# Returning the expert groups' gated sums to the tokens: fp32 products, or a rounded part and a remainder in fp32r

**Trace summary.** How to read it: one execution, slowest core, us unless ns; L and a number is a source line. 1 busy time by engine, 2 the same in 40 slices (tenths; PEclk the granted TensorE clock), 3 DMA queues, 4 the chain that set the end, 5 groups by cost and what they waited for, 6 DMA issues and landing times.

```text
span 1449.0 us, 19176 instructions
## 1 busy us (share of the span) xinstructions
PE 1391.0 (96%) x7598; PEld 1122.3 (77%) x7598; DVE 1158.2 (80%) x1348; ACT 788.2 (54%) x767; POOL 107.0 (7%) x180
## 2 busy tenths in 40 slices
PE   3999999999999999999999999999999999999998
PEld 3979877787899977766578887778879998776654
DVE  7689789876788888889867887898668756799886
ACT  3567653345534466567656675434455435666673
POOL 2030011100011000000010400211000000000000
PEclk9999999999999999999999999999999999999999
DMA  9844369870678789899966532997417756999994
GB/s 348 258 146 147 115 219 315 282 259 1 251 292 303 259 290 342 312 334 375 338 183 199 166 126 87 335 288 266 157 40 280 243 193 232 319 343 352 351 359 162
DMA packets 174777, 357.46 MB, mean 247 GB/s; under 512 B 12316, under 2 KB 18704, under 8 KB 173664
## 3 DMA queue, kind: packets, MB, share of 16 engines
q1 hardware_dynamic: 161888, 310.91, 62.2%
q0 software_dynamic: 12800, 45.32, 9.0%
HBM read 355.16 MB, written 1.05 MB: 246 GB/s over the span
## 4 chain that ended last, share of the span: by engine, by line
PE 72%; DVE 15%; ACT 7%; issue 3%; DMA 2%; SPq 0%; DVEq 0%; ACTq 0%
PE bank L634 21%; PE bank L636 21%; PE bank L635 21%; DVE w_low L1770 7%; DVE ada_acc L1673 1%; PE bank L1146 1%; DMA ring<-in_ada_w 1%; PE bank L598 1%; ACT w_high_zu L1250 1%; ACT early_high L1250 1%; PE bank L767 1%; ACT w_high_xbc_sc L1225 1%; PE bank L1043 1%; DVE scratch L2368 1%; DMA PT<-in_ada_w 1%
## 5 line engine op out<-in xcount | busy, mean ns | idle before, releaser
L636 PE MATMUL bank<-h_high,w_low 128*128 128x256 f32 x864 | 243.1, 281 | 0.0
L1770 DVE TENSOR_TENSOR w_low<-ring,w_high_qk_score 128x2048 fp32r<-128x2048 f32 x72 | 164.7, 2287 | 35.9 <-ACT w_high_qk_score L1225 20.3
L1770 DVE TENSOR_TENSOR w_low<-ring,w_high_zu 128x2048 fp32r<-128x2048 f32 x66 | 151.1, 2289 | 45.6 <-ACT w_high_zu L1250 28.6
L635 PE MATMUL bank<-w_low,h_high 128*128 128x512 f32 (+2 forms) x480 | 182.3, 380 | 0.0
L1770 DVE TENSOR_TENSOR w_low<-ring,w_high_xbc_sc 128x2048 fp32r<-128x2048 f32 x68 | 155.6, 2288 | 27.9 <-ACT w_high_xbc_sc L1225 25.7
L636 PEld LDWEIGHTS bank<-h_high,w_low 128*128 128x128 f32 x864 | 162.8, 188 | 0.0
L635 PE MATMUL bank<-w_low,rows_high 128*128 128x512 f32 (+2 forms) x384 | 150.9, 393 | 0.0
L1225 ACT ACTIVATE w_high_zu<-ring 128x2048 fp32r<-128x2048 f32 x50 | 95.6, 1911 | 70.0 <-PE bank L636 68.5
L1225 ACT ACTIVATE w_high_xbc_sc<-ring 128x2048 fp32r<-128x2048 f32 x50 | 95.6, 1912 | 63.0 <-PE bank L636 59.1
L1225 ACT ACTIVATE w_high_qk_score<-ring 128x2048 fp32r<-128x2048 f32 x52 | 99.5, 1913 | 31.2 <-PE bank L636 29.0
L635 PEld LDWEIGHTS bank<-w_low,h_high 128*128 128x128 f32 x480 | 90.8, 189 | 18.6 <-issue 1.9
(11 more groups left out here) (475 smaller groups left out, 3695.4 us busy)
## 6 DMA issues: line engine op xcount, KB each, us to landing
ring<-in_w_in SPq DMA_DIRECT2D x64, 1024.0 KB, 5.1
ring<-in_exp_w_up SPq DMA_DIRECT2D x64, 1024.0 KB, 5.8
ring<-in_exp_w_down SPq DMA_DIRECT2D x64, 1024.0 KB, 5.2
ring<-in_exp_w_gate SPq DMA_DIRECT2D x62, 1024.0 KB, 5.4
ada_buf<-in_ada_w POOLq DMA_DIRECT2D x40, 512.0 KB, 6.7
PT<-in_ada_w POOLq DMA_DIRECT2D x40, 512.0 KB, 7.4
ring<-in_w_branch SPq DMA_DIRECT2D x12, 1024.0 KB, 5.3
ring<-in_w_out SPq DMA_DIRECT2D x8, 1024.0 KB, 6.6
```

What stands on the lines that cost most here:

```text
L635: mm(out_, lh, rl, start=False, stop=False, skip_group_check=True)
L636: return mm(out_, ll, rh, start=False, stop=stop, skip_group_check=True)
L1770: V.tensor_tensor(w_low[:, slot, :, cols], ring[:, slot, :, cols], high[:, :, cols], ALU.subtract).then_inc(w_split, 1)
```

**Old kernel.**

| what | value |
|---|---|
| median of 3 runs | 1455.17 us |
| span of the profiled execution | 1449.0 us |
| PE busy | 1391.0 us (96%) |
| DVE busy | 1158.2 us (80%) |
| ACT busy | 788.2 us (54%) |
| chain that ended last | PE 72%, DVE 15%, ACT 7%, issue 3%, DMA 2% |
| mean granted TensorE clock | 0.996 |
| L1146 (`send_back`), PE | 48 matmul records, 592 ns median |

**Task.**

```python
h = rms_norm(x, norm2_g[l]) * (1.0 + scale2) + shift2
x = x + gate2 * grouped_moe(h, ...)

def grouped_moe(h, router_w, router_bias, w_gate, w_up, w_down):
    ...                      # each token picks one of 4 groups, and 2 of the group's 4 experts
    out = jnp.zeros_like(t)
    for e in range(N_EXPERTS):                                   # 16
        hid = jax.nn.silu(t @ w_gate[e]) * (t @ w_up[e])         # 1024 -> 512
        out = out + combine[:, e:e + 1] * (hid @ w_down[e])      # 512 -> 1024
    return out.reshape(bsz, seq, dm)
```

**Patch.** The gated sums of groups 1 and 2 are split: ACT copies `group_sum` to a rounded `sum_high`, DVE subtracts to get `sum_low` in the place of `group_sum`, and each product of the return becomes two fp32r products, with the 0/1 matrix itself kept in fp32r for these groups. Group 3 keeps its single fp32 product. ACT's copy stands in its program of experts 9 and 13 between the rounding of the hidden rows and of the expert's second up unit (`u + 3`), after waits for `gate_sum` and for the dense sums' last addition to `x` (`add_gated`); DVE's subtraction stands behind its split of unit `u + 3`. The token returns wait for DVE's subtraction, the next group's down products still for `gate_sum`.

```diff
-        back = part_of("bd_qt", "back", next(words), [3, SEQ], F32)
+        at = next(words)
+        back = part_of("bd_qt", "back", at, [2, SEQ])
+        back_last = part_of("bd_qt", "back_last", at + 2 * SEQ, [SEQ], F32)
...
         group_sum = scratch[:, 0:D_MODEL]
+        sum_low = part_of("scratch", "sum_low", 0, [D_MODEL])
+        sum_high = part_of("scratch", "sum_high", D_MODEL, [D_MODEL])
...
                         if r > 1:
-                            pe.wait_ge(sum_ready, l * 4 + r - 1)
+                            pe.wait_ge(sum_made, l * 2 + r - 1)
...
                 def send_back(r, t, j, b):
 
-                    n = CAPS[r]
-                    mm(bank[:, b, :], back[0:n, r - 1, t * P:t * P + P], group_sum[0:n, j * W:j * W + W],
-                       start=True, stop=True).then_inc(back_in, 1)
+                    n, ts, js = CAPS[r], slice(t * P, t * P + P), slice(j * W, j * W + W)
+                    if r == EG - 1:
+                        last = mm(bank[:, b, :], back_last[0:n, ts], group_sum[0:n, js], start=True, stop=True)
+                    else:
+                        mm(bank[:, b, :], back[0:n, r - 1, ts], sum_high[0:n, js], start=True, stop=False,
+                           skip_group_check=True)
+                        last = mm(bank[:, b, :], back[0:n, r - 1, ts], sum_low[0:n, js], start=False, stop=True,
+                                  skip_group_check=True)
+                    last.then_inc(back_in, 1)
...
                     round_hidden(e - 1)
+                    if e > 2 * EPG and e % EPG == 1:
+                        n = CAPS[e // EPG - 1]
+                        act.wait_ge(dense_added, (l + 1) * TT)
+                        act.wait_ge(sum_made, l * 2 + e // EPG - 1)
+                        A(sum_high[0:n, :], group_sum[0:n, :], ACT.Copy).then_inc(sum_rounded, 1)
                     round_expert_unit(u + 3)
...
-                                    gate_bc[0:n, 1, c0:c1], ALU.mult).then_inc(sum_ready, 1)
+                                    gate_bc[0:n, 1, c0:c1], ALU.mult).then_inc(sum_ready if r == EG - 1 else sum_made, 1)
+
+                def split_sum(r):
+
+                    n = CAPS[r]
+                    dve.wait_ge(sum_rounded, l * 2 + r)
+                    V.tensor_tensor(sum_low[0:n, :], group_sum[0:n, :], sum_high[0:n, :], ALU.subtract).then_inc(sum_ready, 1)
...
                     split_expert(u + 3)
+                    if r > 1 and k == 1:
+                        split_sum(r - 1)
```

More of the change, by code:

```diff
@@ L364, in hybrid_trunk @@
         hidT_in, sum_ready = sem("hidT_in"), sem("sum_ready")
+        sum_made, sum_rounded = sem("sum_made"), sem("sum_rounded")
         back_in, back_used, dense_used, gate2_used = (
@@ L2535, in _ @@
                 b = job("back3")
-                V.tensor_copy(back[0:CAPS[3], 2, :], b[0:CAPS[3], 0:SEQ])
+                V.tensor_copy(back_last[0:CAPS[3], :], b[0:CAPS[3], 0:SEQ])
                 for r in (1, 2, 3):
```

**Estimate beforehand.** TensorE was taken to bound the kernel where the change acts: 1455.2 - 6.1 (cheaper products) + 10.2 (waits over two layers) = 1459.3 us, put at 1460 us for slow restarts, range 1453 to 1467 us.

**Effect.** Change in run time: +0.5%.

The changed kernel took 1462.2 us (median of 7 runs) against 1454.86 us for the kernel before in the same comparison. The ratio is 1.005 with a 95% interval of 1.0034 to 1.0067: it is slower, by about 7.3 us. The prediction had 1460 us.

What follows compares the result with a forecast made beforehand.

Steps and rivals of the forecast that it cites:

- The gain: Returns of the row groups: two fp32r passes replace single fp32 products, 0.76 us saved per tile, eight times, 6.1 us in all.
- The wait at expert 9: Copy waits for DVE's addition to x, delaying unit u + 3's rounding and remainder; TensorE stands about 3.0 us longer per layer.
- The wait at expert 13: Copy waits for the gated sum alone; copy, rounding and remainder end near 685.1, a new TensorE wait of about 2.1 us.
- DVE's subtraction of the sum costs nothing: Behind the held unit's remainder on DVE: the subtraction ends before TensorE is through that unit, so it adds 0 us.
- slow restarts of TensorE: After the new waits: allowance that raised the sum of 1459.3 us to the forecast 1460 us.
- strongest way to the other side: ACT and DVE get far enough ahead of TensorE to hide the copies; about 1449 us; faster by over 0.3% had chance 0.14.

**Why the prediction was right, and where its sum was off.**

**The cause.** One ACT copy of 1.06 us stands in front of a weight rounding that TensorE needs soon, and it waits for DVE. With the copy moved behind that rounding and all else of the change kept, the kernel took 1446.74 us (0.9949 of the kernel before); with the copy alone added to the kernel before, 1466.84 us (1.0098). So the products gain what they were meant to gain, about 6 us, and the copy's place loses more, about 14 us in waits and low clock: 1462.2 us against 1454.86 us.

**The gain, forecast at 6.1 us, was right.** It was summed as eight returns of 1.72 us that become four products of 0.24 us each. With the copy out of the way the stage of the row groups got 3.14 and 3.16 us shorter in the two layers, 6.3 us. The Trainium skill ("FP8 and Floating Point Precision", TensorE Precision Notes) says that a true fp32 product makes four passes through the array. The trace agrees roughly: 0.86 us for an fp32 product against 0.23 us for one fp32r product.

**The wait at expert 9, forecast at 3.0 us more, was right.** From the product before to the first product of the held unit the kernel before took 0.42 us in both layers, the changed one 3.44 and 3.43 us: 3.0 us more each time. The order of steps was as forecast: gated sum, addition to the tokens, copy, rounding, remainder, product. The copy took 1.06 us, not the 0.95 us estimated by halving a rounding of twice the size: by 1.06 us for 1024 elements and 1.91 us for 2048 about 0.2 us of it, an estimate, does not shrink with the size. The Trainium skill ("ScalarE: Activation LUTs", What ACT_TABLE_LOAD costs) gives 186 ns plus 0.833 ns per element for such an instruction, an estimate of 1039 ns for 1024 elements; the trace's 1059 ns agrees within 2%.

**The wait at expert 13, forecast at 2.1 us, was right.** There the copy waits for the gated sum alone, and the forecast's own times add up to 2.0 us. The same step went from 0.24 to 2.21 us in layer 0 and to 2.22 us in layer 1, 2.0 us more.

**That DVE's subtraction of the sum costs nothing was right.** With the copy moved, the four subtractions of 1.22 us are still there, and the step to the held unit's first product at expert 9 is 0.42 us, as in the kernel before.

**The step that was mis-sized: 0.7 us for slow restarts of TensorE.** After the 3 us waits TensorE did not just restart slowly; its granted clock fell to the 1.2 GHz level, 0.50 of full. In layer 0 fourteen steps took 5.99 us instead of 14 x 0.23 = 3.22 us, in layer 1 eight took 3.34 us instead of 1.84 us: 2.8 + 1.5 = 4.3 us in the profiled execution. The Trainium skill ("TensorE: Matmul & The Clock Gate", What's actually happening) says of the clock gate that "the default state is throttled, and activity releases the throttle". The trace agrees in part: in the stage of the change the level fell at a wait of 3.05 us and came back under products, but ahead of it, in the kernel before, it fell at 596.3 us behind 32 products of one column, with no wait.

With it the sum closes. Waits 2 x (3.0 + 2.0) = 10.0 us, low clock 4.3 us, products -6.3 us: 8.0 us. From ACT's rounding of the hidden rows at expert 9 to the layer's last additions the two layers took 4.6 + 3.3 = 7.9 us more in the profiled execution than in that of the kernel before, and the runs 7.3 us more. With the copy alone, the same waits and 1.6 us of low clock make 11.6 us, which is what its stage grew by. That the low clock comes at all, and for how long, differed from run to run (last section), so the 4.3 us is this execution's, not a constant of the change.

The clock of all runs gives a second reading. A product took 0.43 us at the level of 0.50 and 0.23 us at full clock, so a run loses about its length times what its mean granted clock lacks to 1, an estimate. The means were 0.9903 for the changed kernel, 0.9927 for the kernel before and 0.9940 with the copy behind the rounding, which makes 14.2, 10.6 and 8.7 us. By this the low clock costs the changed kernel 3.6 us more than the kernel before, and 10.0 + 3.6 - 6.3 is the measured 7.3 us; of the 8.6 us gained with the copy behind the rounding about 2 us are the clock's. Why the runs of that kernel had the higher clock is not shown.

The forecast's strongest way to the other side, that ACT and DVE run far enough ahead for the copy to hide, did not happen with the copy where it stood: ACT was early, and stood 2.85 us in front of the copy until DVE's addition ended.

**What to carry to other kernels.**

When engines run their programs in order, a new instruction that waits for another engine delays everything behind it on its own; before placing it, look at what stands behind it and how soon that is needed. Here the order rounding, copy instead of copy, rounding turned 0.5% slower into 0.5% faster, of which a part, by the estimate above, is the clock's. Price a new wait of TensorE with the clock it may cost afterwards, not with its length alone.

**What the runs showed of the hardware.**

- The granted clock fell behind waits of TensorE of 3.05 us in three of four cases, and behind waits of 1.8 to 2.0 us in one of eight, counted over the changed kernel and the two variants that kept the copy ahead of the rounding. In the changed kernel it fell 0.9 and 0.3 us before TensorE restarted, with the copy alone 0.3 us after, and with the addition made earlier 1.4 us after the restart, when products had already run at full speed. I had not expected it behind 2 us of wait; no run here shows what decides it.
- The granted clock also fell without any wait. In all five profiled executions the low level set in during, or within 0.4 us behind, the 32 one-column products that stand shortly ahead of expert 9 in layer 0: in the kernel before these started at 592.61 us, the clock was 1.00 until 596.3 us and 0.50 from 597 to 599 us.
- Behind the waits each low stretch cost between 1.5 and 2.8 us (2.8 and 1.5 in the changed kernel's two layers, 1.6 with the copy alone, 1.6 with the addition made earlier), half of the wait or more.
